# MLP up and embedding gate projections as seven half-size block products for eight, sums of weights on GpSimd

## The chip, the core and the metric

The kernel runs on one core of a Trainium2 chip. The metric is the device time of one execution in microseconds (us). Five engines work side by side, each through its own instructions in order, and they meet only at semaphores: TensorE (PE: matmuls into PSUM), VectorE (DVE), ScalarE (ACT), GpSimd (POOL) and SyncE (SP), which here only issues DMAs. PEld in a profile is TensorE's loading of weights.

## The reference

One step of an encoder layer over 512 prompt tokens and 32 sample tokens, 1024 features, all in float32:

```
h = rms_norm(x, g_mix) @ w_in                    # then a pooling branch and stick-breaking attention
x = x + merged @ w_out                           # merged: the two gated branches
x = x + square(relu(rms_norm(x, g_mlp) @ w_up)) @ w_down       # w_up 1024 x 4096, w_down 4096 x 1024
x = x + sigmoid(rms_norm(x, g_ple) @ w_ple_gate) * (p @ w_ple_proj)   # gate 1024 x 1024, proj 256 x 1024
y = rms_norm(x, g_final)                         # y, the new k and v rows and the pooling state go out
```

The change touches the third and fourth lines; everything up to `w_out` stays as it was.

## The kernel before

Activations lie features first: `xt` holds x as 8 feature blocks (KT) of 128 partitions by 544 tokens (TOK, in two halves of 272, HALF). A weight tile is 128 output features by 1024 inputs (512 KB), or 8 blocks of 128x128. Float32 accuracy comes from splitting each operand in two fp32r parts: ScalarE copies the tile to `w_hi` (L403), VectorE subtracts to get `w_lo` (L931), and each block product is three matmuls, hi by hi, hi by lo and lo by hi (`dense`, L662 to L668). A tile is so 8 blocks x 2 halves x 3 = 48 matmuls of 272 columns. `weights(t)` makes TensorE wait for a tile's `w_lo`; the splits run three tiles ahead (AHEAD) into a ring of four (W_RING).

The order is written out by hand on every engine. After the mixer come 8 tiles of `w_out`, then four chunks (CHUNKS) of 8 `w_up` tiles and 8 `w_down` tiles, then 8 gate tiles, each with an embedding projection of 12 matmuls behind it (`product`, L643 to L645), and the final norm. The normalizing factor `rn` is per token, so it is applied to a product and not before it; its sum of squares is a TensorE reduction (`stats`, L690), whose root ScalarE takes and VectorE refines (L959 to L964).

Around an `w_up` tile: VectorE multiplies the result by `rn` (L968), takes max(h,0)*h (L1199), ScalarE copies to `b_hi` (L601), VectorE makes `b_lo` (L1202). Around a `w_down` tile, VectorE adds the result to `xt` (`add_residual`, L1177). In the last chunk and in the `w_out` stage the new `xt` block is also split into `a_hi` (L407) and `a_lo` (L936), squared (L413) and summed (L946). A result takes two PSUM banks, a slot; there are four slots, and `take` makes TensorE wait until the slot's last result was read. The embeddings and `w_ple` are split in one go after the last chunk (L617, L619, L950, L953). In the gate stage each tile goes through sigmoid (L628), times the projection (L1227), add to `xt` (L1229), square and sum. GpSimd does nothing after the mixer. In the final stage VectorE scales `xt` eight times (L1234) and SyncE stores it.

## Time and profile before

| | us |
|---|---|
| three runs | 856.9, 860.54, 860.7 |
| median | 860.54 |
| span of the profiled execution | 858.6 |
| TensorE busy | 820.6 |
| VectorE busy | 437.6 |
| ScalarE busy | 290.6 |
| GpSimd busy | 71.9 |

The span is what the profile gives as that execution's time, from its first to its last instruction; it lies within the three runs. Line numbers are those of the kernel before. Times in timelines count from the start of the span.

### The profile page before, as it was taken

How to read it: one execution, taken by the hardware profiler on the slowest of the kernel's cores; microseconds unless marked ns; L12 is line 12 of the kernel's file. 1: busy time of each engine (PE TensorE's matmuls, PEld its weight loads, DVE VectorE, ACT ScalarE, POOL GpSimd, SP SyncE). 2: the span in 40 equal slices, each digit the busy share in tenths (PEclk: the TensorE clock that was granted, in tenths of full speed). 3: DMA queues.
4: the chain of work that ended last, by engine and by line, in shares of the span. 5: the costliest groups of instructions: out<-in, count | busy, mean ns of one | idle time of the engine just before them, and what ended most of it. 6: DMA issues, size and time to landing. Idle time of an engine off the chain costs nothing.

```text
span 858.6 us, 14955 instructions
## 1 busy us (share of the span) xinstructions
PE 820.6 (96%) x6328; PEld 808.8 (94%) x6328; DVE 437.6 (51%) x511; ACT 290.6 (34%) x337; POOL 71.9 (8%) x131
## 2 busy tenths in 40 slices
PE   4999999999996999999999999999999999999992
PEld 4999999999996989999999999999999999999992
DVE  7654454454445527655653355424553255556645
ACT  5254433424565443433221122212221122334311
POOL 6031040150240000000000000000000000000000
PEclk8999999999998989999999999999999999999996
DMA  6333131122220102521322222222222222221102
GB/s 216 106 96 123 63 113 51 67 105 74 72 79 30 70 26 74 173 86 63 108 93 95 90 82 73 98 98 73 96 89 84 98 75 79 95 97 42 59 1 104
DMA packets 22955, 73.27 MB, mean 85 GB/s; under 512 B 3329, under 2 KB 3329, under 8 KB 22913
## 3 DMA queue, kind: packets, MB, share of 16 engines
q1 hardware_dynamic: 19728, 67.38, 23.2%
q10 hardware_dynamic: 2928, 5.20, 1.8%
q8 instruction: 34, 0.56, 0.3%
q0 software_dynamic: 256, 0.06, 0.0%
q14 instruction: 9, 0.07, 0.0%
HBM read 68.12 MB, written 4.52 MB: 85 GB/s over the span
## 4 chain that ended last, share of the span: by engine, by line
PE 88%; DVE 7%; ACT 3%; issue 2%; DMA 0%; POOL 0%; DVEq 0%; SPq 0%; ACTq 0%
PE psum L662 26%; PE psum L668 26%; PE psum L665 26%; PE psum L715 3%; PE psum L643 2%; PE psum L645 2%; PE psum L644 2%; DVE a_lo L936 1%; ACT w_hi L403 1%; DVE w_lo L931 1%; DVE gates L1169 1%; DVE gates L1130 1%; DVE xt L1234 1%; PE psum L690 0%; DMA xt<-x_t 0%
## 5 line engine op out<-in xcount | busy, mean ns | idle before, releaser
L662 PE MATMUL psum<-a_hi,w_hi 128*128 128x272 f32 x1280 | 270.3, 293 | 12.3 <-DVE a_lo L936 10.9
L668 PE MATMUL psum<-a_hi,w_lo 128*128 128x272 f32 x1280 | 267.1, 290 | 0.0
L665 PE MATMUL psum<-a_lo,w_hi 128*128 128x272 f32 x1280 | 266.2, 290 | 0.0
L662 PEld LDWEIGHTS psum<-a_hi,w_hi 128*128 128x128 f32 x1280 | 202.9, 190 | 15.7 <-DVE a_lo L936 12.1
L665 PEld LDWEIGHTS psum<-a_lo,w_hi 128*128 128x128 f32 x1280 | 203.3, 190 | 0.0
L668 PEld LDWEIGHTS psum<-a_hi,w_lo 128*128 128x128 f32 x1280 | 202.2, 191 | 0.0
L931 DVE TENSOR_TENSOR w_lo<-raw,w_hi 128x1024 fp32r<-128x1024 f32 x119 | 148.3, 1246 | 75.9 <-ACT w_hi L403 74.9
L403 ACT ACTIVATE w_hi<-raw 128x1024 fp32r<-128x1024 f32 x119 | 124.9, 1050 | 131.3 <-PE psum L668 130.2
L662 PE MATMUL psum<-b_hi,w_hi 128*128 128x272 f32 x640 | 132.5, 288 | 1.2 <-DVE b_lo L1172 1.2
L668 PE MATMUL psum<-b_hi,w_lo 128*128 128x272 f32 x640 | 132.5, 288 | 0.0
L665 PE MATMUL psum<-b_lo,w_hi 128*128 128x272 f32 x640 | 131.9, 288 | 0.0
L662 PEld LDWEIGHTS psum<-b_hi,w_hi 128*128 128x128 f32 x640 | 100.6, 188 | 1.4 <-DVE b_lo L1172 1.4
L665 PEld LDWEIGHTS psum<-b_lo,w_hi 128*128 128x128 f32 x640 | 100.6, 189 | 0.0
L668 PEld LDWEIGHTS psum<-b_hi,w_lo 128*128 128x128 f32 x640 | 99.9, 189 | 0.0
L1177 DVE TENSOR_TENSOR xt<-psum,xt 128x544 f32<-128x544 f32 x40 | 29.0, 725 | 106.3 <-PE psum L668 106.3
L601 ACT ACTIVATE b_hi<-work 128x544 fp32r<-128x544 f32 x32 | 21.1, 659 | 142.2 <-DVE work L1199 142.2
L968 DVE TENSOR_TENSOR work<-psum,rn 128x544 f32<-128x544 f32 x32 | 23.2, 724 | 52.6 <-PE psum L668 52.5
L643 PE MATMUL psum<-b_hi 128*128 128x272 f32 (+4 forms) x102 | 32.6, 319 | 8.7 <-DVE gates L1021 5.5
L370 POOL TENSOR_SCALAR_AFFINE_SELECT work<-work 128x128 f32<-128x128 f32 x64 | 20.5, 354 | 211.4 <-DVE work L1000 120.7
L407 ACT ACTIVATE a_hi<-xt,vec 128x544 fp32r<-128x544 f32 x24 | 17.5, 747 | 56.8 <-DVE xt L1177 56.0
L1202 DVE TENSOR_TENSOR b_lo<-work,b_hi 128x544 fp32r<-128x544 f32 x32 | 23.2, 725 | 23.2 <-ACT b_hi L601 23.2
L645 PE MATMUL psum<-b_hi,b_lo 128*128 128x272 f32 (+4 forms) x102 | 32.2, 315 | 0.0
(144 smaller groups left out, 615.7 us busy)
## 6 DMA issues: line engine op xcount, KB each, us to landing
raw<-w_tiles SPq DMA_DIRECT2D x119, 512.0 KB, 3.2
xt<-x_t SPq DMA_DIRECT2D x8, 272.0 KB, 5.2
y_t<-xt SPq DMA_DIRECT2D x8, 272.0 KB, 2.1
k_t<-ev ACTq DMA_DIRECT2D x4, 272.0 KB, 2.1
v_t<-ev ACTq DMA_DIRECT2D x4, 272.0 KB, 3.8
gates<-w_ple ACTq DMA_DIRECT2D x1, 1024.0 KB, 7.3
gates<-p_t ACTq DMA_DIRECT2D x1, 544.0 KB, 3.6
raw<-w_tiles SPq DMA_DIRECT2D x2, 256.0 KB, 3.7
```

Of the source, the lines that this page charges most:

```text
L403: act.activation(w_hi[:, s, :, :].rearrange("p k c -> p (k c)"), raw[:, t % RAW_RING, :], ACT.Copy).then_inc(whi_done, 1)
L601: act.activation(cols(b_hi, k), work[:, (k % 2) * TOK:(k % 2 + 1) * TOK], ACT.Copy).then_inc(hhi_done, 1)
L643: pe.matmul(out, hi, rhi, start=first, stop=False, skip_group_check=True)
L645: return pe.matmul(out, lo, rhi, start=False, stop=last, skip_group_check=True)
L662: pe.matmul(base[:, h, :], w_hi[:, s, wk, :], cols(hi, k, h * HALF, (h + 1) * HALF), start=(q == 0), stop=False, skip_group_check=True)
L665: pe.matmul(base[:, h, :], w_hi[:, s, wk, :], cols(lo, k, h * HALF, (h + 1) * HALF), start=False, stop=False, skip_group_check=True)
L668: mm = pe.matmul(base[:, h, :], w_lo[:, s, wk, :], cols(hi, k, h * HALF, (h + 1) * HALF), start=False, stop=(q == len(ks) - 1), skip_group ...
L715: mm = pe.matmul(z, lhs[:, :], part[:, SOF + Z_OFF[c]:SOF + Z_OFF[c] + Z_LEN[c]], start=False, stop=(c == QB - 1), skip_group_check=True)
L931: dve.tensor_tensor(w_lo[:, s, :, :].rearrange("p k c -> p (k c)"), raw[:, t % RAW_RING, :], w_hi[:, s, :, :].rearrange("p k c -> p (k c)" ...
L968: return dve.tensor_tensor(halves(out), result(n) if banks is None else banks, halves(rn[:, :]), ALU.mult)
L1177: dve.tensor_tensor(halves(xt[:, m, :]), result(n), halves(xt[:, m, :]), ALU.add).then_inc(taken, 1)
L1202: dve.tensor_tensor(cols(b_lo, k), h, cols(b_hi, k), ALU.subtract).then_inc(hlo_done, 1)
```

## The change

Each 1024 by 256+256 piece of `w_up`, and each half of the gate, becomes a group. Its weight is cut in four quarters, A11, A12, A21, A22 (first index: half of the output features, second: half of the inputs), its input in four (half of the features by half of the tokens). Seven products of half size stand for eight. Their weight sides (SIDES) are three plain quarters with A11 among them, A12 and A22, and four sums S1 to S4; their input sides (OPERAND) are B11, B21, B22 and four differences. A product is 2 x 4 blocks x 3 = 24 matmuls of 272 columns, so a group has 168 where it had 192. There are eight groups for `w_up` (two a chunk, called even and odd here) and two for the gate; each gate group is followed by four projections.

What else moves: GpSimd forms S1 to S4 of each group (128x1024 adds, `sums`) from quarters that SyncE loads into eight buffers. Seven weight splits serve a group, where four tiles did. The products of a group accumulate in two PSUM slots, X and Y, and partial results are read between: ScalarE copies A11, S1, S2 and A22 into `h_of` (`copy_quarter`), VectorE adds S4, S3 and A12 to them (`add_quarter`). A half of the group's hidden features (128x1088) is then multiplied by `rn` (`scaled`), squared twice on ScalarE (`hidden_hi`) and split on VectorE (`hidden_lo`). The input sides are made in the `w_out` stage and in the last down stage by `operand_hi` and `operand_lo`, two of seven per block in blocks 0 to 3 and five in blocks 4 to 7. The first two down tiles take their inputs in four rounds. The embeddings are loaded late, and the loops over chunks are written out.

```diff
+SIDES = ("A11", "S1", "S2", "S4", "S3", "A12", "A22")
+NT1, B11, B21, B22, NT2, T3, T4 = range(7)
+OPERAND = (B11, NT1, NT2, B22, T3, B21, T4)
+IN_X = (True, False, True, False, True, False, True)
+OPENS = (True, True, False, False, False, True, False)
+BY_ACT = (True, True, True, False, False, False, True)
+LOADS = ("A11", "A21", "A22", "A12")
+UP_GROUPS = 2 * CHUNKS
...
+    def group(stage, g, pair, stat=None):
+        for s in range(T_UP):
+            seq.append(((stage, g, s), 2 * pair + (not IN_X[s]), BY_ACT[s]))
...
+            def freed(n):
+                old = n - RAW_BUFS
+                c, j = divmod(old, 16)
+                if c == CHUNKS:
+                    return t_group(UP_GROUPS, SIDES.index(("S4", "S3", "A22", "A12")[j]))
+                if j < 8:
+                    return t_group(2 * c + j // 4, SIDES.index(("S4", "S3", "A22", "A12")[j % 4]))
+                return t_down(c, j - 8)
...
+                pool.wait_ge(*landed["A21"])
+                pool.wait_ge(*landed["A22"])
+                if g:
+                    pool.wait_ge(wlo_done, t_group(g - 1, SIDES.index("S1")) + 1)
+                else:
+                    pool.wait_ge(yblo_done, 2)
+                pool.tensor_tensor(s_of[:, 0, :], w["A21"], w["A22"], ALU.add).then_inc(sum_done, 1)
+                pool.wait_ge(*landed["A11"])
+                pool.wait_ge(sum_done, 4 * g + 1)
+                if g:
+                    pool.wait_ge(wlo_done, t_group(g - 1, SIDES.index("S2")) + 1)
+                pool.tensor_tensor(s_of[:, 1, :], s_of[:, 0, :], w["A11"], ALU.add).then_inc(sum_done, 1)
+                pool.tensor_tensor(w["A21"], w["A21"], w["A11"], ALU.add).then_inc(sum_done, 1)
+                pool.wait_ge(*landed["A12"])
+                pool.wait_ge(sum_done, 4 * g + 3)
+                pool.wait_ge(wlo_done, t_group(g, SIDES.index("A11")) + 1)
+                pool.tensor_tensor(w["A11"], s_of[:, 1, :], w["A12"], ALU.add).then_inc(sum_done, 1)
...
+                of = 8 * nth + q
+                if q >= 2:
+                    act.wait_ge(ulo_done, of - 1)
+                act.activation(parts[:, first:first + 2, :], halves(xt[:, m, :]), ACT.Copy, scale=g[:, m:m + 1])\
+                   .then_inc(xg_done, 1)
+                square(q, (nth + 1) * KT, m)
+                act.wait_ge(t_done, of + 1)
+                if m < 4:
+                    act.activation(u_hi[:, NT1:B11 + 1, j, :], parts[:, P_NT1:P_B11 + 1, :], ACT.Copy)\
...
+            def copy_quarter(g, n, s):
+                act.wait_ge(full, n + 1)
+                half, token_half, sign = {"A11": (0, 0, 1.0), "S1": (1, 1, -1.0), "S2": (0, 1, 1.0),
+                                          "A22": (1, 0, -1.0)}[SIDES[s]]
+                act.activation(made(g, half, token_half), slot(n), ACT.Copy, scale=sign).then_inc(copied, 1)
+            def hidden_hi(g, half):
+                h = made_half(g, half)
+                act.wait_ge(rel_done, 2 * g + half + 1)
+                k = 4 * half + 2 * (g % 2)
+                act.activation(b_hi[:, k * TOK:(k + 2) * TOK], h, ACT.Square).then_inc(hhi_done, 1)
+                act.activation(h, h, ACT.Square).then_inc(hhi_done, 1)
...
+                    if g % 2 == 1 and s == 0:
+                        hidden_hi(g - 1, 1)
...
+                        act.wait_ge(hlo_done, 2 * g - 1 + s)
+                    if s == T_UP - 1:
+                        hidden_hi(g, 0)
+                    if BY_ACT[s]:
+                        copy_quarter(g, n, s)
...
+                        root(3)
+                        tables(SIGMOID)
+                        embedding_hi(0)
+                        embedding_hi(1)
+                    if g == 1 and s < 4:
+                        act.wait_ge(res_done, s + 1)
+                        square(s, 3 * KT, ORDER[s])
...
+                place_for(n)
+                out, op = slot(n), OPERAND[s]
+                for two in range(2):
+                    for k in range(KT // 2):
+                        if made_by is not None and two == 0:
+                            pe.wait_ge(ulo_done, made_by + 2 * k + (1 if op in (B11, NT1) else 2))
+                        for w_part, u_part in ((w_hi, u_hi), (w_hi, u_lo), (w_lo, u_hi)):
+                            mm = pe.matmul(out[:, two, :], w_part[:, t % W_RING, 2 * k + two, :],
+                                           u_part[:, op, k, :], start=(OPENS[s] and k == 0 and w_part is w_hi
+                                                                       and u_part is u_hi),
+                                           stop=(k == KT // 2 - 1 and w_part is w_lo), skip_group_check=True)
+                return mm
...
+                for ks, nth in (((0, 1), 1), ((4, 5), 2), ((2, 3), 3), ((6, 7), 4)):
+                    for q in range(2):
+                        t, n = t_down(c, q), NTH[("down", c, q)]
+                        if nth == 1:
+                            weights(t)
+                            place_for(n)
...
-            embeddings_lo()
-            dve.wait_ge(full, N_STAT2 + 1)
-            inverse_rms(result(N_STAT2), 3, taken)
-            for m in range(KT):
-                n, s = gate_result(m), gates[:, KT + m, :]
...
-                n = N_PLE + 2 * m + 1
-                dve.wait_ge(psig_done, m + 1)
+                    link(dve.scalar_tensor_tensor(out=parts[:, P_NT2, :], in0=parts[:, P_B22, :], scalar=-1.0,
+                                                  in1=parts[:, P_NT1, :], op0=ALU.mult, op1=ALU.subtract))
+                    link(dve.tensor_tensor(parts[:, P_T3, :], parts[:, P_B22, :], parts[:, P_B12, :], ALU.subtract))
+                    dve.scalar_tensor_tensor(out=parts[:, P_T4, :], in0=parts[:, P_NT2, :], scalar=-1.0,
...
+                c = made(g, half, token_half)
+                dve.wait_ge(copied, copied_count(NTH[(stage, g % UP_GROUPS, 2)]))
                 dve.wait_ge(full, n + 1)
-                dve.tensor_tensor(halves(s), result(n), halves(s), ALU.mult).then_inc(taken, 1)
-                dve.wait_ge(taken, n + 1)
-                dve.tensor_tensor(xt[:, m, :], xt[:, m, :], s, ALU.add).then_inc(res_done, 1)
-                add_square(m, 3 * KT)
-            dve.wait_ge(full, N_STAT3 + 1)
-            inverse_rms(result(N_STAT3), 4, taken)
+                dve.tensor_tensor(c, c, slot(n), op).then_inc(taken, 1)
...
+                stage = "up" if g < UP_GROUPS else "ple"
...
+                if relu:
+                    dve.scalar_tensor_tensor(out=h[:, half, :, :], in0=h[:, half, :, :], scalar=0.0, in1=rn_twice,
+                                             op0=ALU.max, op1=ALU.mult).then_inc(rel_done, 1)
+                else:
+                    dve.tensor_tensor(h[:, half, :, :], h[:, half, :, :], rn_twice, ALU.mult).then_inc(rel_done, 1)
...
+                k = 4 * half + 2 * (g % 2)
+                dve.wait_ge(hhi_done, 2 * (2 * g + half + 1))
+                dve.tensor_tensor(b_lo[:, k * TOK:(k + 2) * TOK], made_half(g, half),
...
+                    if s == 0 and g % 2 == 1:
+                        scaled(g - 1, 1, True)
+                    ahead(t_up(g, s))
+                    if s == 0 and g % 2 == 1:
+                        hidden_lo(g - 1, 1)
+                    if s == 2 and g == 0:
...
+                    if not BY_ACT[s]:
+                        add_quarter(g, NTH[("up", g, s)], s)
+                    if SIDES[s] == "A12":
+                        scaled(g, 0, True)
+                    if s == T_UP - 1:
+                        hidden_lo(g, 0)
...
+            def embedded(q):
+                m, g, n = ORDER[q], q // (KT // 2), NTH[("proj", q)]
+                h = (h_two if g else h_of)[:, m // 4, m % 2, :]
+                dve.wait_ge(psig_done, 2 * g + m // 4 + 1)
+                dve.wait_ge(full, n + 1)
+                dve.tensor_tensor(halves(h), slot(n), halves(h), ALU.mult).then_inc(taken, 1)
+                dve.wait_ge(taken, taken_count(n))
+                dve.tensor_tensor(xt[:, m, :], xt[:, m, :], h, ALU.add).then_inc(res_done, 1)
+                add_square(q, 3 * KT)
...
+                scaled(UP_GROUPS + g, 1, False)
+                ahead(t_ple(g, T_UP))
+                for q in range(KT // 2):
+                    embedded(KT // 2 * g + q)
+            statistics("stat3", 4)
```

ScalarE in the up stage. Before, a split and a copy alternate (`b_hi` is the hidden half that the down tiles read):

```order
L601 ACTIVATE b_hi<-work 128x544 [waits h_done]
L403 ACTIVATE w_hi<-raw 128x1024 [waits full,raw_in1]
L601 ACTIVATE b_hi<-work 128x544 [waits h_done]
L403 ACTIVATE w_hi<-raw 128x1024 [waits full,raw_in0]
L601 ACTIVATE b_hi<-work 128x544 [waits h_done]
L403 ACTIVATE w_hi<-raw 128x1024 [waits full,raw_in1]
```

Now, where an even group ends and an odd one begins (`h_of<-psum` copies A22 at the first place, A11 at the second):

```order
L859 ACTIVATE b_hi<-h_of 128x1088 [waits rel_done]
L860 ACTIVATE h_of<-h_of 128x1088
L852 ACTIVATE h_of<-psum 128x2x272 [waits full]
L635 ACTIVATE w_hi<-raw_more 128x1024 [waits full,sum_done]
L859 ACTIVATE b_hi<-h_of 128x1088 [waits rel_done]
L860 ACTIVATE h_of<-h_of 128x1088
L852 ACTIVATE h_of<-psum 128x2x272 [waits full,hlo_done]
L635 ACTIVATE w_hi<-raw_more 128x1024 [waits full,sum_done]
```

Two squares now stand before each of the two copies, and the second pair waits for VectorE's `rel_done`.

VectorE in the gate stage, before, from the first tile (`gates` is the gate):

```order
L931 TENSOR_TENSOR w_lo<-raw,w_hi 128x1024 [waits whi_done,dve_own]
L968 TENSOR_TENSOR gates<-psum,rn 128x544 [waits full]
L1227 TENSOR_TENSOR gates<-psum,gates 128x544 [waits full,psig_done]
L1229 TENSOR_TENSOR xt<-xt,gates 128x544 [waits taken]
L943 COPY work<-ev 128x544 [waits sq_done]
L931 TENSOR_TENSOR w_lo<-raw,w_hi 128x1024 [waits whi_done]
L968 TENSOR_TENSOR gates<-psum,rn 128x544 [waits full]
L1227 TENSOR_TENSOR gates<-psum,gates 128x544 [waits full,psig_done]
L1229 TENSOR_TENSOR xt<-xt,gates 128x544 [waits taken]
```

Now, from the last split before the first four projections; the four `w_lo` at the end belong to the second group's S4, S3, A12 and A22:

```order
L1282 TENSOR_TENSOR w_lo<-s_of,w_hi 128x1024 [waits whi_done]
L1625 TENSOR_TENSOR h_of<-psum,h_of 128x544 [waits full,psig_done]
L1627 TENSOR_TENSOR xt<-xt,h_of 128x544 [waits taken]
L1295 COPY work<-ev 128x544 [waits sq_done]
L1625 TENSOR_TENSOR h_of<-psum,h_of 128x544 [waits full,psig_done]
L1627 TENSOR_TENSOR xt<-xt,h_of 128x544 [waits taken]
L1298 TENSOR_TENSOR work<-work,ev 128x544 [waits sq_added,sq_done]
L1625 TENSOR_TENSOR h_of<-psum,h_of 128x544 [waits full,psig_done]
L1627 TENSOR_TENSOR xt<-xt,h_of 128x544 [waits taken]
L1298 TENSOR_TENSOR work<-work,ev 128x544 [waits sq_added,sq_done]
L1625 TENSOR_TENSOR h_of<-psum,h_of 128x544 [waits full,psig_done]
L1627 TENSOR_TENSOR xt<-xt,h_of 128x544 [waits taken]
```

The splits, which stood once in each tile, now stand behind four projections with their squares' sums.

## Rows read from the trace of the kernel before

**Rows 1.** The page, part 1: busy us, share of the span, instructions.

```profile
PE 820.6 (96%) x6328; PEld 808.8 (94%) x6328; DVE 437.6 (51%) x511; ACT 290.6 (34%) x337; POOL 71.9 (8%) x131
```

**Rows 2.** Stretches, one inside the MLP: length, each engine busy, clock, DMA.

```profile
440.00:490.00 50.00, 50.00 (x402) 50.00 (x401) 17.79 (x19) 9.88 (x10) 0.00 (x0) 1.00 0.28 95
```

**Rows 3.** Waits of TensorE: us in total, times, longest us.

```profile
PE psum L643 <- DVE b_lo L953: 1.6, 1, 1.6
```

**Rows 4.** Timeline, VectorE, a down stage: start us, length us, line, tile.

```profile
453.07 0.73 DVE L1177 TENSOR_TENSOR xt<-psum,xt 128x544 f32<-128x544 f32 x1 [3.69 <-PE psum L668]
...
483.14 0.72 DVE L1177 TENSOR_TENSOR xt<-psum,xt 128x544 f32<-128x544 f32 x1 [3.69 <-PE psum L668]
```

**Rows 5.** Groups by shape: count, busy us, mean ns, idle before.

```profile
L403 ACT ACTIVATE w_hi<-raw 128x1024 fp32r<-128x1024 f32 x119 | 124.9, 1050 | 131.3 <-PE psum L668 130.2 <-DMA raw<-w_tiles 0.9 <-issue 0.2
...
L931 DVE TENSOR_TENSOR w_lo<-raw,w_hi 128x1024 fp32r<-128x1024 f32 x119 | 148.3, 1246 | 75.9 <-ACT w_hi L403 74.9
...
L1177 DVE TENSOR_TENSOR xt<-psum,xt 128x544 f32<-128x544 f32 x40 | 29.0, 725 | 106.3 <-PE psum L668 106.3
...
L541 ACT ACTIVATE a_hi<-psum,vec 128x544 fp32r<-128x544 f32 x4 | 2.8, 709 | 3.5 <-PE psum L645 3.5
...
L413 ACT ACTIVATE ev<-xt 128x544 f32<-128x544 f32 x28 | 18.2, 649 | 16.7 <-DVE xt L1229 11.8 <-POOL work L337 2.4 <-DVE work L946 2.4
```

**Rows 6.** DMA issues: count, KB each, median us from issue to landing.

```profile
raw<-w_tiles SPq DMA_DIRECT2D x119, 512.0 KB, 3.2
```

**Rows 7.** Timeline, VectorE, end of the MLP and the refinement behind it.

```profile
777.79 0.72 DVE L1177 TENSOR_TENSOR xt<-psum,xt 128x544 f32<-128x544 f32 x1 [1.75 <-PE psum L668]
...
782.69 1.29 DVE L950 TENSOR_TENSOR b_lo<-gates,b_hi 128x1088 fp32r<-128x1088 f32 x1 [1.93 <-ACT b_hi L619]
...
788.99 0.73 DVE L963 TENSOR_TENSOR ev<-ev,work 128x544 f32<-128x544 f32 x1
```

**Rows 8.** Timeline, ScalarE, there and in the first root.

```profile
779.76 1.10 ACT L617 ACTIVATE b_hi<-gates 128x1088 fp32r<-128x1088 f32 x1
...
786.85 0.66 ACT L417 ACTIVATE ev<-work 128x544 f32<-128x544 f32 x1 [4.19 <-DVE work L959]
...
788.22 1.28 ACT L422 ACT_TABLE_LOAD   x1
```

**Rows 9.** Timeline, GpSimd, start of the kernel and mixer.

```profile
11.30 1.71 POOL L337 TENSOR_TENSOR work<-work,ev 128x544 f32<-128x544 f32 x1
...
109.64 1.15 POOL L350 TENSOR_TENSOR gates<-upad 128x573 f32<-128x573 f32 x1
...
110.88 2.28 POOL L350 TENSOR_TENSOR gates<-gates 128x571 f32<-128x571 f32 x1
```

**Rows 10.** Timeline, VectorE, at the same times.

```profile
10.20 4.94 DVE L936 SCALAR_TENSOR_TENSOR a_lo<-xt,vec,a_hi 128x544 fp32r<-128x544 f32 x3
...
109.63 2.53 DVE L1005 TENSOR_TENSOR b_lo<-work,b_hi 128x1280 fp32r<-128x1280 f32 x1 [1.46 <-ACT b_hi L465]
...
112.08 0.68 DVE L1088 TENSOR_TENSOR b_lo<-psum,b_hi 128x512 fp32r<-128x512 f32 x1
...
112.68 1.56 DVE L931 TENSOR_TENSOR w_lo<-raw,w_hi 128x1024 fp32r<-128x1024 f32 x1
```

**Rows 11.** Timeline, TensorE after idle: in brackets the idle before and its releaser.

```profile
269.94 0.59 PE L643 MATMUL psum<-b_hi 128*128 128x272 f32 x1 [5.54 <-DVE gates L1021]
...
786.24 0.39 PE L643 MATMUL psum<-b_hi 128*128 128x272 f32 x1 [1.55 <-DVE b_lo L953]
...
843.86 2.15 PE L690 MATMUL psum<-work,negone 128*128 128x272 f32 x4 [3.19 <-DVE work L946]
```

**Rows 12.** Stretches of 1 us after the first of these idles.

```profile
272.00:273.00 1.00, 0.96 (x4) 0.96 (x5) 0.55 (x1) 0.42 (x1) 0.00 (x0) 0.50 0.00 0
...
274.00:275.00 1.00, 0.54 (x5) 0.32 (x3) 0.45 (x1) 0.94 (x2) 0.00 (x0) 1.00 0.00 0
```

**Rows 13.** Timeline, VectorE, the tail.

```profile
839.20 0.72 DVE L968 TENSOR_TENSOR gates<-psum,rn 128x544 f32<-128x544 f32 x1 [3.00 <-PE psum L668]
```

More of the change, by code:

```diff
@@ L630, in _ @@
                     tables(LOG_EXP)
-                act.wait_ge(res_done, m + 1)
-                square(m, 3 * KT)
-            act.wait_ge(taken, taken_by(N_STAT3))
+                    for q in range(KT // 2, KT):
+                        act.wait_ge(res_done, q + 1)
+                        square(q, 3 * KT, ORDER[q])
+            act.wait_ge(taken, taken_count(NTH[("stat3",)]))
             root(4)
@@ new lines, in statistics, with group_of @@
+            def statistics(name, n_squares):
+                place_for(NTH[(name,)])
+                pe.wait_ge(sq_added, n_squares)
+                out = slot(NTH[(name,)])
+                for h in range(2):
+                    mm = pe.matmul(out[:, h, :], negone[:, :].bitcast(F32), acc[:, h * HALF:(h + 1) * HALF],
+                                   start=True, stop=True)
+                mm.then_inc(full, 1)
+            def group_of(stage, g, tiles, made_by=None, stat=None, n_squares=0):
+                for s in range(T_UP):
+                    product_of(tiles + s, NTH[(stage, g, s)], s, made_by).then_inc(full, 1)
+                    if s == 1 and stat:
+                        statistics(stat, n_squares)
@@ L912, in _ @@
                 mm.then_inc(full, 1)
-            take(N_STAT3)
-            pe.wait_ge(sq_added, 4 * KT)
-            stats(N_STAT3).then_inc(full, 1)
+            for g in range(2):
+                first = g == 0
+                group_of("ple", g, t_ple(g, 0), KT if first else None, "stat2" if first else None, 3 * KT)
+                for q in range(KT // 2):
+                    embedding(KT // 2 * g + q)
+            statistics("stat3", 4 * KT)
         @block.vector
@@ new lines, in _ @@
+            for g in range(2):
+                for s in range(T_UP):
+                    ahead(t_ple(g, s))
+                    if s == 2 and g == 0:
+                        statistics("stat2", 3)
+                        embedding_lo(0)
+                        embedding_lo(1)
+                    if not BY_ACT[s]:
+                        add_quarter(UP_GROUPS + g, NTH[("ple", g, s)], s)
+                    if SIDES[s] == "A12":
+                        scaled(UP_GROUPS + g, 0, False)
+                scaled(UP_GROUPS + g, 1, False)
+                ahead(t_ple(g, T_UP))
+                for q in range(KT // 2):
+                    embedded(KT // 2 * g + q)
```

560 lines of the change are left out of this document (378 added, 182 removed).

## The prediction, made before the result was known

> **What bounds the kernel now.** I read the page's part 1 first: TensorE is busy for 820.6 us of the span of 858.6, VectorE for half of it, GpSimd hardly [rows 1]. Then the stretches: in the MLP TensorE is busy for 50.00 of 50 us at clock 1.00, its higher level of 2.4 GHz [rows 2]. Its waits name little in the stages that change: 1.6 us for the embeddings' `b_lo` [rows 3]. The MLP is TensorE's alone. In a down stage two results that are five tiles apart are added at 453.07 and 483.14, so a tile takes 6.014 us and a matmul 125.3 ns [rows 4]. A tile needs 1.05 us of ScalarE and 1.25 of VectorE for its split [rows 5]; the gaps of those two are cover. Last I read what the two-input work of VectorE does beside GpSimd's, since the change brings GpSimd into stretches where it slept.
>
> **What goes.** `up` has 32 tiles = 1536 matmuls, then 8 groups of 168 = 1344: 192 fewer at 0.1253 give -24.05. The gate goes from 384 to 336: -6.0, which I book with its stage. A product is 24 x 0.1253 = 3.005 us, a group 21.04. The loads keep their volume; a quarter lands 3.2 us after its issue [rows 6], and eight buffers stand where two stood, so I cost loads at nothing, hidden by the products ahead. Splits become seven per 21 us on two engines, 1.05 and 1.25 each: 36 and 42% of a product's time, hidden too as long as nothing long stands ahead of one.
>
> **The first group: +2.4.** Its A11 takes a slot whose last `w_out` result (the eighth) VectorE must first have added: about 1.1 us by add and semaphores (0.73, [rows 4]). The operands of the last block come through copy, differences, split (0.71 to 0.73 each, [rows 5]) while GpSimd forms its first sums: 0.5. The root and three refinement steps (0.66 and 0.73, [rows 7, 8]) hold VectorE before the add of S4: A12 some 0.9 late. In sum 2.4, with bounds of 1.1 and 2.9.
>
> **The odd groups: 4 x 0.8 = +3.2.** ScalarE's order now puts two squares of 128x1088 ahead of the copies of A22 and A11. Such a pass takes 1.10 us [rows 8]. From the odd group's start: copy of A22 (0.71), VectorE's `scaled` (1.30), a `w_hi` and two squares, copy of A11 done at 6.7; S2 needs that slot at 6.01. So 0.75 to 1.25 a group; I take 0.8.
>
> **The down stages: 4 x 0.75 = +3.0.** Here VectorE meets GpSimd. When three `a_lo` of VectorE, normally 0.78 us each, meet GpSimd's add of 1.71, they take 4.94 [rows 9, 10]: together no faster than one after the other. At 109.63 VectorE's split takes 2.53 us, against about 1.5 for 1280 columns by its rate, beside an add of GpSimd of 1.15 [rows 9, 10]. But a split from PSUM (0.68) ran inside GpSimd's 2.28 undisturbed [rows 9, 10], so the two exclude each other where VectorE reads two SBUF inputs. In the stage the next even group's sums can begin when A22 lands, 0.5 + 3.2 = 3.7 to 3.95 us in. VectorE's split of the third down tile is due at 3.87, a tie. A sum of 1024 columns takes 1024/573 x 1.15 = 2.06. If GpSimd is first, the queue on VectorE is split 6.0 to 7.2, GpSimd again to 9.26, then `hidden_lo` (1.29, [rows 7]) to 10.5, where the third of the four rounds of the first two tiles wants it at 9.02 (1.5 tiles in): 1.5 lost. If VectorE is first, 0. I take the half: 3.0 in four chunks, bounds 0 and 6.0. "SBUF — State Buffer" of the Trainium skill, section "Who interferes with whom", says that the two engines share a port pair behind an exclusive lock, and that whoever starts first keeps it for the whole instruction. By that rule VectorE, 0.08 us ahead, would win, and the sum would be 3.0 lower, 859.5, still no change. The rows agree with the exclusion but not quite with the order: 109.63 (VectorE) stands against 109.64 (GpSimd), and it is GpSimd's that ran in its normal time [rows 9, 10].
>
> **The gate stage: +17.5.** I count from the end of the last down tile, 0.2 us before the add at 777.79 [rows 7]; from there the old kernel has 81.0 us to its end.
> - A11, S1, statistics (1.08, half of the 2.15 that its four matmuls take after the idle at 843.86, [rows 11]), S2, S4, S3 run without a gap to 16.1. The 1.6 us for the embeddings [rows 3] is gone.
> - S2 ends at 10.1, its copy and the two halves of the root (0.66, [rows 8]) at 12.33. Behind that VectorE has in order three refinement steps (0.73), two embedding splits (0.7), the split of A22 (1.24), the add of S4 (0.73). A12 needs that add, for its slot. GpSimd starts the second group's three sums at about 11.9, 2.06 each. In turns (sum from 11.9, step, sum, step, sum, step from 19.5, then the four others) the split of A22 ends at 22.8 and A12 starts at 23.55: 7.45 us idle. Without the collision ScalarE's table load (1.28, [rows 8]), embeddings and `w_hi` set it: 1.85.
> - After an idle of 5.54 us at 269.94 the clock was 0.50, its lower level of 1.2 GHz, still so at 272 to 273 and back at 1.00 by 274, some 3.3 us of work at half speed; after 1.55 us, at 786.24, matmuls kept their length [rows 11, 12]. So the idle of 7.45 costs half of 3.3, 1.65, more; one of 1.85 nothing.
> - A12 and A22 end at 31.2, four projections (12 x 0.1253 = 1.5 each) at 37.2, A11 of the second group at 40.2.
> - S1's slot needs the projection to be taken; that stands on VectorE behind the sum of squares of the one before it, and the square stands on ScalarE behind the copy of A11: idle 2.8.
> - S2 ends at 49.0. The split of S4 stands on VectorE behind all four projections (the order shown with the change), each with a trip to ScalarE and back (0.73 + 0.73 + 0.65 + 0.73, [rows 4, 5]): idle 6.4, then half a clock again, 1.65.
> - A22 ends at 69.05. What follows is serial: copy (0.71), `scaled` (1.30), sigmoid (1.10), the table load, then four times product, add, square, sum, 2.9 each: 14.75 to the last statistics, where the old tail had 4.9 from its last gate tile (0.2 before VectorE reads it at 839.20, [rows 13]) to 843.86. At 83.8 the statistics start; from there 14.75 to the end as before (858.6 - 843.86, [rows 11]).
> That is 98.55 against 81.0: +17.5, the 6.0 of the products counted. Bounds: +8.6 (no collision, which takes 5.6 of idle, and neither loss of the clock) and +22.6 (a third loss of it, and sums at the rate of the 544 columns in 1.71 us [rows 9], so 3.22 each and 3.5 more for three).
>
> **Sum.** -24.05 + 2.4 + 3.2 + 3.0 + 17.5 = +2.05 on the profiled execution's 858.6, which lies within the three runs, 1.9 below their median; on the median of 860.54 it gives 862.5. All low bounds give -24.05 + 1.1 + 3.0 + 0 + 8.6 = -11.3, all high ones -24.05 + 2.9 + 5.0 + 6.0 + 22.6 = +12.5: 849 to 873.
>
> **Rivals.**
> - Faster: GpSimd and VectorE hardly disturb each other in these shapes. For it: the split from PSUM that ran undisturbed, and 1.56 us for a split of 1024 columns at 112.68 with GpSimd at work until 113.16, against 1.25 alone [rows 5, 9, 10]. Against it: the 4.94 and the 2.53. It takes 5.6 and 1.65 from the gate stage and 3.0 from the down stages: 862.5 - 10.25 = 852.
> - Slower: GpSimd gets in first in every down stage. Place: VectorE's split of the third down tile; price 1.5 a chunk, so another 3.0; it decides once A22 lands before about 3.9 us into the stage. For it: 3.2 to landing and the near tie that GpSimd won. Against it: one late load, or one that waits behind another in SyncE's queue, moves the sums past the split. It gives 865.5, and with a third loss of the clock in the gate stage (after the idle of 2.8, a length that no row shows) 867.
> - The whole gain stays: all waits hidden, 30 us kept, 830. Against it stands the serial tail alone, which costs 10.
> - It doesn't do what it says: TensorE takes longer per matmul since operands now lie elsewhere. The same shapes ran at 125.3 ns wherever rows stand; I give it nothing of its own.
>
> **How the numbers follow.** Forecast (a tie in the down stages, the collision in the gate stage) 0.45, own range 858 to 866; the faster rival 0.20; the slower one 0.33; the whole gain 0.02. About 0.5%, 4.3 us, is what a measurement of this kernel can tell from no change. The faster rival lies below 856.2 almost whole, the slower one above 864.8 for the most part, the forecast between with a little on either side: faster 0.21, same 0.43, slower 0.36. The range of 8 in 10 goes from the faster rival's centre to the slower one's with a third loss and some more: 850 to 871.
>
> **What would show it.** Right: 24 matmuls in 3.0 us; in each odd group a wait of TensorE for ScalarE's copy of A11, some 0.8; in the first gate group an idle of about 7.5 before A12, ended by VectorE's add, with clock 0.50 behind it and GpSimd's adds beside stretched VectorE steps; idles near 2.8 and 6.4 in the second; 14.7 from the last gate product to the last statistics. Wrong: VectorE's splits at 1.25 beside GpSimd's sums, or any wait of several us inside the MLP, which I have nowhere: there each product's split has about 1.8 us to spare, and one late load would cost more than all my terms there.

## The result and the profile after

The changed kernel takes 873.41 us (median of 4 runs, 873.12 to 874.82), the one before 858.72 (4 runs, 856.88 to 860.70): ratio 1.0163, 95% interval 1.0128 to 1.0199. It is slower, by 1.6%; 862.5 in a range of 850 to 871 was forecast.

First the page, part 1, as [rows 1]:

```profile
PE 801.0 (92%) x6088; PEld 787.9 (90%) x6088; DVE 511.6 (59%) x537; ACT 372.5 (43%) x421; POOL 174.6 (20%) x171
```

TensorE runs 240 matmuls less and is busy for 19.6 us less; the span is 13.1 longer. The stages say where; their ends are read from TensorE's timeline, and the idle ahead of a stage's first matmul is counted with that stage.

| us | before | forecast | after |
|---|---|---|---|
| to the end of `w_out` (code not touched) | 391.8 | 391.8 | 388.5 |
| up and down stages | 385.8 | 370.3 | 378.3 |
| gate stage to the end | 81.0 | 98.5 | 104.9 |
| span | 858.6 | 860.6 | 871.7 |

The first line differs by how long the clock stood at 1.2 GHz in the mixer (up to there its mean is 0.97 before and 0.98 after); in the three kernels below that change nothing up to there it is 388.7, 389.0 and 392.6. So stages are compared. TensorE's timeline after idle, as [rows 11], answers to the forecast almost line by line:

```profile
396.61 0.57 PE L1190 MATMUL psum<-u_hi,w_hi 128*128 128x272 f32 x1 [7.95 <-DVE w_lo L1282]
...
429.67 0.36 PE L1190 MATMUL psum<-u_hi,w_hi 128*128 128x272 f32 x1 [1.77 <-ACT h_of L852]
...
520.94 0.37 PE L1190 MATMUL psum<-u_hi,w_hi 128*128 128x272 f32 x1 [0.55 <-ACT h_of L852]
...
769.88 0.39 PE L1190 MATMUL psum<-u_hi,w_hi 128*128 128x272 f32 x1 [1.79 <-DVE u_lo L1532]
...
794.51 0.56 PE L1190 MATMUL psum<-u_hi,w_hi 128*128 128x272 f32 x1 [7.96 <-DVE w_lo L1282]
...
814.02 0.36 PE L1190 MATMUL psum<-u_hi,w_hi 128*128 128x272 f32 x1 [2.46 <-DVE h_of L1625]
...
827.81 0.59 PE L1190 MATMUL psum<-u_hi,w_hi 128*128 128x272 f32 x1 [6.00 <-DVE w_lo L1282]
...
856.89 2.15 PE L1201 MATMUL psum<-work,negone 128*128 128x272 f32 x4 [8.61 <-DVE work L1298]
```

In order: before the first group; two of the four odd groups; inside A11, before A12, S1 and S4 of the gate stage; before the last statistics. Forecast were 1.1 for the first, 0.8 for the odd groups, nothing inside A11, and 7.45, 2.8, 6.4 and 8.75 for the last four. The first line is the miss.

There GpSimd makes the first group's sums:

```profile
376.90 2.40 POOL L599 TENSOR_TENSOR s_of<-raw,raw_more 128x1024 f32<-128x1024 f32 x1 [72.25 <-DMA raw_more<-w_tiles]
...
379.44 2.41 POOL L604 TENSOR_TENSOR s_of<-s_of,raw 128x1024 f32<-128x1024 f32 x1
...
381.81 2.59 POOL L605 TENSOR_TENSOR raw<-raw 128x1024 f32<-128x1024 f32 x1
...
384.53 2.43 POOL L609 TENSOR_TENSOR raw<-s_of,raw_more 128x1024 f32<-128x1024 f32 x1
```

And VectorE, as [rows 10], with one undisturbed step of a later block as the last row:

```profile
379.63 2.52 DVE L1537 TENSOR_TENSOR h_of<-h_of 128x272 f32<-128x272 f32 x1
...
382.18 2.51 DVE L1538 SCALAR_TENSOR_TENSOR h_of<-h_of 128x272 f32<-128x272 f32 x1
...
384.62 2.92 DVE L1298 TENSOR_TENSOR work<-work,ev 128x544 f32<-128x544 f32 x1
...
395.79 0.72 DVE L1520 TENSOR_TENSOR xt<-psum,xt 128x544 f32<-128x544 f32 x1
...
761.43 0.44 DVE L1537 TENSOR_TENSOR h_of<-h_of 128x272 f32<-128x272 f32 x1
```

The step at 761.43 takes 0.44 us; the two like it at 379.63 and 382.18 take 2.5, and the add at 384.62 2.92 for 0.72. With the step ahead of them (1.38 for 0.44 at 378.22) four small steps stood in VectorE's queue, and each waited for one whole sum of GpSimd. No semaphore makes them wait, so these two engines meet elsewhere than at semaphores too, unlike what the section on the core says. The block came 6.4 us late (6.97 us from add to add for a block of this kind in the last down stage, 13.41 here), and with it the add at 395.79, on whose slot A11 waits. The row at 396.61 names the split just ahead of that add; the add ended at 396.51.

In the down stages the same meeting cost nothing. GpSimd, then VectorE, in the third of them:

```profile
631.45 3.33 POOL L599 TENSOR_TENSOR s_of<-raw,raw_more 128x1024 f32<-128x1024 f32 x1 [29.93 <-DMA raw_more<-w_tiles]
```

```profile
631.29 1.22 DVE L1282 TENSOR_TENSOR w_lo<-raw_more,w_hi 128x1024 fp32r<-128x1024 f32 x1
...
633.56 2.37 DVE L1578 TENSOR_TENSOR b_lo<-h_of,b_hi 128x1088 fp32r<-128x1088 f32 x1 [1.05 <-ACT h_of L860]
```

The near tie was there: the stage's first matmul is at 627.41, VectorE's split began 3.88 us into it, the sum 4.04. The split, 0.16 ahead, kept its 1.22, and the sum took 3.33 for 2.40. `hidden_lo` then waited for the sum (2.37 for 1.29) and ended at 635.93, 0.5 before it was due. The rule from the Trainium skill ("SBUF — State Buffer", "Who interferes with whom") that whoever starts first keeps the ports agrees here. In the first and the fourth of these stages it went the same way, with the split 0.26 and 0.16 ahead; in the second a load landed a microsecond later, and the sum began at 5.02, behind the split.

In the gate stage the idle before A12 is about what was forecast (7.96 for 7.45), though the sums met other steps. GpSimd, then VectorE (the last refinement step, two embedding splits of 0.7, one weight split of 1.24):

```profile
784.28 2.85 POOL L599 TENSOR_TENSOR s_of<-raw 128x1024 f32<-128x1024 f32 x1 [23.19 <-DMA raw<-w_tiles]
...
789.88 2.81 POOL L605 TENSOR_TENSOR raw<-raw,raw_more 128x1024 f32<-128x1024 f32 x1
```

```profile
784.16 0.73 DVE L1307 SCALAR_TENSOR_TENSOR rn<-ev 128x544 f32<-128x544 f32 x1
784.92 5.58 DVE L1616 TENSOR_TENSOR b_lo<-raw_more,b_hi 128x544 fp32r<-128x544 f32 x2
...
790.42 3.36 DVE L1282 TENSOR_TENSOR w_lo<-raw_more,w_hi 128x1024 fp32r<-128x1024 f32 x1
```

The forecast had the sums taking turns with the three refinement steps. Their load landed later, the first began at 784.28, and the refinement, over at 784.89, kept its time; the turns fell on the three splits behind it.

Last the clock, in stretches of 2 us behind the idles of 7.95, 1.77, 1.79 and 2.46 (columns as in [rows 2]): 0.50, 1.00, 0.50, 0.50.

```profile
398.00:400.00 2.00, 2.00 (x11) 2.00 (x10) 1.97 (x2) 0.00 (x0) 2.00 (x2) 0.50 0.00 0
...
430.00:432.00 2.00, 2.00 (x18) 2.00 (x17) 1.59 (x3) 1.94 (x3) 0.00 (x0) 1.00 0.40 162
...
771.00:773.00 2.00, 2.00 (x11) 2.00 (x10) 1.19 (x3) 1.08 (x2) 0.00 (x0) 0.50 0.00 0
...
816.00:818.00 2.00, 2.00 (x10) 2.00 (x10) 0.00 (x0) 0.00 (x0) 0.00 (x0) 0.50 0.00 0
```

### The profile page after: what moved, and what is told of

It is laid out like the page before. It is cut to its first block, busy times and chain, and to the rows that moved or that the text cites. A ratio compares the mean times of both kernels' runs of the same rounds, so it can differ in the third digit from the quotient of the medians.

```text
span 871.7 us, 14287 instructions
## 1 busy us (share of the span) xinstructions
PE 801.0 (92%) x6088; PEld 787.9 (90%) x6088; DVE 511.6 (59%) x537; ACT 372.5 (43%) x421; POOL 174.6 (20%) x171
## 3 DMA queue, kind: packets, MB, share of 16 engines
q1 hardware_dynamic: 20304, 68.99, 23.9%
## 4 chain that ended last, share of the span: by engine, by line
PE 67%; DVE 18%; ACT 9%; issue 4%; DMA 0%; POOL 0%; DVEq 0%; SPq 0%; ACTq 0%
PE psum L1190 19%; PE psum L962 14%; PE psum L968 13%; PE psum L965 13%; DVE w_lo L1282 4%; PE psum L1015 2%; PE psum L943 2%; PE psum L945 1%; PE psum L944 1%; ACT w_hi L627 1%; ACT h_of L829 1%; DVE u_lo L1543 1%; DVE xt L1520 1%; ACT w_hi L635 1%; DVE a_lo L1288 1%
## 5 line engine op out<-in xcount | busy, mean ns | idle before, releaser
L1190 PE MATMUL psum<-u_hi,w_hi 128*128 128x272 f32 x560 | 167.5, 299 | 29.7 <-DVE w_lo L1282 21.9
L1190 PE MATMUL psum<-u_lo,w_hi 128*128 128x272 f32 x560 | 165.9, 296 | 0.0
L1190 PE MATMUL psum<-u_hi,w_lo 128*128 128x272 f32 x560 | 165.8, 296 | 0.0
L962 PE MATMUL psum<-a_hi,w_hi 128*128 128x272 f32 x640 | 137.2, 296 | 11.2 <-DVE a_lo L1288 10.1
L1190 PEld LDWEIGHTS psum<-u_hi,w_hi 128*128 128x128 f32 x560 | 109.9, 196 | 31.8 <-DVE w_lo L1282 22.5
L968 PE MATMUL psum<-a_hi,w_lo 128*128 128x272 f32 x640 | 133.9, 291 | 0.0
L965 PE MATMUL psum<-a_lo,w_hi 128*128 128x272 f32 x640 | 133.6, 291 | 0.0
L962 PEld LDWEIGHTS psum<-a_hi,w_hi 128*128 128x128 f32 x640 | 101.6, 191 | 14.3 <-DVE a_lo L1288 11.0
L1190 PEld LDWEIGHTS psum<-u_lo,w_hi 128*128 128x128 f32 x560 | 109.8, 196 | 0.1
L1190 PEld LDWEIGHTS psum<-u_hi,w_lo 128*128 128x128 f32 x560 | 109.6, 196 | 0.0
```

The lines of the kernel that those rows point to most:

```text
L962: pe.matmul(base[:, h, :], w_hi[:, s, wk, :], cols(hi, k, h * HALF, (h + 1) * HALF), start=(opens and q == 0), stop=False, skip_group_chec ...
L965: pe.matmul(base[:, h, :], w_hi[:, s, wk, :], cols(lo, k, h * HALF, (h + 1) * HALF), start=False, stop=False, skip_group_check=True)
L968: mm = pe.matmul(base[:, h, :], w_lo[:, s, wk, :], cols(hi, k, h * HALF, (h + 1) * HALF), start=False, stop=(closes and q == len(ks) - 1), ...
L1190: mm = pe.matmul(out[:, two, :], w_part[:, t % W_RING, 2 * k + two, :], u_part[:, op, k, :], start=(OPENS[s] and k == 0 and w_part is w_hi ...
```

## The experiments

Each kernel is the changed one with the edit shown. "MLP" and "gate" are the second and third line of the table above, from the profile of that run, which is of one execution, not of the median one.

| | median us | ratio to before (95%) | MLP | gate |
|---|---|---|---|---|
| before | 858.6 to 859.4 | | 385.8 | 81.0 |
| changed | 873.4 | 1.0163 (1.0128, 1.0199) | 378.3 | 104.9 |
| all sums narrow | 855.5 | 0.9960 (0.9934, 0.9986) | 367.4 | 95.2 |
| first sums narrow | 862.8 | 1.0050 (1.0031, 1.0069) | 367.4 | 102.8 |
| gate order | 864.4 | 1.0063 (1.0039, 1.0086) | 378.0 | 92.6 |
| odd groups' order | 869.7 | 1.0134 (1.0105, 1.0163) | 374.2 | 105.0 |
| first sums early | 878.9 | 1.0237 (1.0183, 1.0290) | 377.5 | 103.1 |
| second gate sums late | 870.2 | 1.0110 (1.0069, 1.0150) | 378.0 | 98.7 |
| all five orders | 857.5 | 0.9975 (0.9949, 1.0000) | 374.5 | 85.1 |
| up groups only | 845.8 | 0.9857 (0.9833, 0.9882) | 373.4 | 80.2 |
| same, sums on VectorE | 848.6 | 0.9881 (0.9857, 0.9905) | 377.4 | 80.3 |
| same, sums fill gaps | 846.0 | 0.9858 (0.9836, 0.9879) | 373.1 | 80.2 |
| same, next sums sooner | 847.6 | 0.9863 (0.9843, 0.9883) | 374.5 | 81.2 |
| same, copy first | 845.5 | 0.9855 (0.9838, 0.9873) | 372.6 | 80.3 |

**What GpSimd's sums cost.** Two kernels take the length of the sums away and leave their waits: in all groups (shown), and in the first two (`if g < 2` for `if True`). They leave out 960 of the 1024 columns of each such sum.

```diff
+                c = slice(0, 64 if True else D_MODEL)
-                pool.tensor_tensor(s_of[:, 0, :], w["A21"], w["A22"], ALU.add).then_inc(sum_done, 1)
+                pool.tensor_tensor(s_of[:, 0, c], w["A21"][:, c], w["A22"][:, c], ALU.add).then_inc(sum_done, 1)
...
+            link(pool.memset(s_of[:, :, :], 0.0))
```

> GpSimd's sums of all groups run over 64 columns instead of 1024, with the same waits and signals (the other 960 columns of each sum are left out, so S1 to S4 are not the sums of weights there); the price of GpSimd beside VectorE is taken away, everything else stays. The changed kernel had 873.4 us, with 8.1 us of idle before the first group, half a clock behind it, and 8.0 of idle before A12 of the first gate group. Theory (GpSimd's adds and VectorE's two-input work exclude each other, and that makes the first group and A12 late): the first idle falls to about 1.1, the one before A12 to about 1.9, the two stretches at half clock behind them go, some 18 us in all: about 855. Rival (the operands' chain between ScalarE and VectorE, and the order in the gate stage, are as long without GpSimd): 4 us or less, 869 or more.

> As the kernel with all sums narrow, but only those of the first two up groups run over 64 columns (960 columns of each of their sums are left out). Theory: the first idle falls from 8.1 to about 1.1 and the stretch at half clock behind it goes, about 10 us: 863, and the gate stage stays as it was, with 8.0 before A12. Rival (the chain of the operands alone makes the first group late): the idle stays above 5, 870 or more.

Measured: 855.5 and 862.8, both as the theory had it. With all narrow, GpSimd, VectorE and TensorE in turn:

```profile
384.42 0.32 POOL L600 TENSOR_TENSOR s_of<-raw,raw_more 128x64 f32<-128x64 f32 x1 [64.97 <-DMA raw_more<-w_tiles]
```

```profile
386.33 0.44 DVE L1540 TENSOR_TENSOR h_of<-h_of 128x272 f32<-128x272 f32 x1
```

```profile
397.16 0.36 PE L1193 MATMUL psum<-u_hi,w_hi 128*128 128x272 f32 x1 [0.86 <-issue]
...
772.19 0.36 PE L1193 MATMUL psum<-u_hi,w_hi 128*128 128x272 f32 x1 [0.99 <-issue]
...
783.57 0.36 PE L1193 MATMUL psum<-u_hi,w_hi 128*128 128x272 f32 x1 [2.07 <-DVE w_lo L1285]
```

A sum takes 0.32 us, VectorE's step its 0.44, and the idles before the first group, in A11 and before A12 fall to 0.86, 0.99 and 2.07. The up and down stages lose 10.9 us, all of it in the first two groups, since both kernels have 367.4 there. The gate stage loses 9.7, of which 7.6 are owed to its own sums (102.8 with only the first ones narrow). The other 2.1 are no price of the first sums that these runs show: in that kernel the clock stayed at 1.00 behind the idle of 2.46, where the changed one lost it.

**The order in the gate stage.**

```diff
+                    if g == 1 and s < 2:
+                        for q in (2 * s, 2 * s + 1):
+                            act.wait_ge(res_done, q + 1)
+                            square(q, 3 * KT, ORDER[q])
...
-                    if g == 1 and s < 4:
-                        act.wait_ge(res_done, s + 1)
-                        square(s, 3 * KT, ORDER[s])
...
+                    if g == 1 and s < 2:
+                        embedded(2 + s)
+                        add_square(1 + s, 3 * KT)
...
-                for q in range(KT // 2):
-                    embedded(KT // 2 * g + q)
+                if g == 0:
+                    embedded(0)
+                    embedded(1)
+                    add_square(0, 3 * KT)
```

> Same work as the changed kernel, only the order in the gate stage differs: on VectorE the splits of the second group's weights stand between the four projections instead of behind them, and a square's sum stands one projection later; on ScalarE the squares stand before the copies of A11 and S1. Theory (the idles of 2.5 and 6.0 in the second gate group come from the order on VectorE and ScalarE): both go, and the two stretches at half clock behind them (1.6 and 2.2): about 12 us, 861. Rival (they come from GpSimd's sums or from the projections themselves): 4 us or less, 869 or more.

The stage is 12.3 us shorter, as the theory said (the median fell by 9.0; the profiled execution, 861.4, is among the fastest of this kernel's eight, 861.1 to 868.5, and where the others lost time no profile shows). Of TensorE's waits there only two above 2 us are left, the one before A12 and the one before the statistics:

```profile
794.74 0.57 PE L1191 MATMUL psum<-u_hi,w_hi 128*128 128x272 f32 x1 [7.96 <-DVE w_lo L1283]
...
844.84 2.15 PE L1202 MATMUL psum<-work,negone 128*128 128x272 f32 x4 [8.61 <-DVE work L1299]
```

**The odd groups.**

```diff
-                    if g % 2 == 1 and s == 0:
-                        hidden_hi(g - 1, 1)
...
                         copy_quarter(g, n, s)
+                    if g % 2 == 1 and s == 0:
+                        hidden_hi(g - 1, 1)
```

> Same work, one order differs: in each odd up group ScalarE copies A11 before it squares the other half of the group before. Theory (the copy behind two squares causes the waits of 1.8 and three times 0.55 at S2): they go, 3.4 to 4.3 us: 869.5. Rival (the squares only move their lateness to the copy of S1 and so to S4, or the hidden half comes late in the down stage): no change, 872 to 875.

All four waits are gone and the stages are 4.1 us shorter: the theory.

**Moving the sums.**

```diff
+            act.wait_ge(yblo_done, 2)
+            for n in range(4):
+                act.dma_start(raw_buf(n), w_tiles[T_MLP + n, :, :]).then_inc(raw_sem(n), 16)
...
+                if g == 0:
+                    pool.wait_ge(ulo_done, KT)
```

> Same work; the first up group's quarters are loaded some 70 us earlier, by ScalarE's queue, into buffers that are free then, so that GpSimd makes S1 to S3 of it ahead of the w_out stage; S4 and the second group's sums wait until VectorE has made all operands. Theory (the first group is late only because GpSimd's full sums fall on VectorE's operand work): with full sums as much is won as with narrow ones (862.8), 861 to 864, with an idle of about 1 before the first group. Rival (the sums cost as much wherever VectorE works, so they only move to the attention branch's end or to the second group): 868 or more.

Slower by 5.4 than the changed kernel: the rival. VectorE, then TensorE:

```profile
321.00 2.17 DVE L1524 TENSOR_TENSOR gates<-gates 128x544 f32<-128x544 f32 x1
...
406.31 8.93 DVE L1294 TENSOR_TENSOR w_lo<-raw_more,w_hi 128x1024 fp32r<-128x1024 f32 x3 [3.65 <-ACT w_hi L644]
```

```profile
348.92 0.78 PE L974 MATMUL psum<-b_hi,w_hi 128*128 128x272 f32 x2 [3.27 <-DVE b_lo L1527]
...
397.56 0.36 PE L1202 MATMUL psum<-u_hi,w_hi 128*128 128x272 f32 x1 [0.86 <-issue]
...
406.88 0.44 PE L1202 MATMUL psum<-u_hi,w_hi 128*128 128x272 f32 x1 [2.12 <-issue]
...
421.52 0.57 PE L1202 MATMUL psum<-u_hi,w_hi 128*128 128x272 f32 x1 [3.81 <-DVE w_lo L1294]
```

The sums now meet the attention branch's adds (2.17 for 0.72); TensorE waits 3.27 in the first tile of `w_out`, where the longest wait of the changed kernel was 1.42, with the clock at 0.50 behind it, and `w_out` ends at 396.5 for 388.5. The idle before the first group is 0.86, but the second group's sums meet three splits (8.93 for 3.7), and S2 (2.12) and A12 (3.81) wait for what is queued behind them.

```diff
-                    pool.wait_ge(wlo_done, t_group(g - 1, SIDES.index("S1")) + 1)
+                    pool.wait_ge(wlo_done, t_group(g - 1, SIDES.index("A22" if g > UP_GROUPS else "S1")) + 1)
```

> Same work; GpSimd's first sum for the second gate group waits for VectorE's split of A22 of the first one, and so starts behind the refinement and the embeddings' splits. Theory: the idle before A12 falls from 8.0 to the 2.1 that it had with narrow sums, and the stretch at half clock behind it goes: about 7.5 us, 866. Rival (the sums then come late for S1 of the second gate group, or meet the adds and the scaled halves): under 3 us, 870 or more.

The median fell by 3.2 only, to the rival's 870. But the gate stage, where alone the edit acts, is 6.2 us shorter, 1.3 less than expected; in the profiled execution `w_out` ended 4.1 us later (392.6 for 388.5), ahead of the edit. The idle before A12 falls to 1.58, and two waits of 1.44 appear behind it, since the sums now meet the adds and the scaling of the first group (the scaling at 798.84 takes 2.75 for 1.29):

```profile
791.95 0.36 PE L1190 MATMUL psum<-u_hi,w_hi 128*128 128x272 f32 x1 [1.58 <-DVE w_lo L1282]
...
803.30 0.39 PE L943 MATMUL psum<-b_hi,w_hi 128*128 128x272 f32 x1 [1.44 <-ACT h_of L852]
...
808.02 0.36 PE L1190 MATMUL psum<-u_hi,w_hi 128*128 128x272 f32 x1 [1.44 <-DVE h_of L1625]
```

So the sums do meet the adds and the scaled halves, as the rival said, at a smaller price than it gave.

Together with the tail's shorter chain (each square's sum one projection later) these orders give:

> Same work; the early first sums, the later sums of the second gate group, the two other orders (copy of A11 before the squares in odd groups; splits between the projections in the gate stage) together, and in the tail each square's sum one projection later. Theory (the places are independent, so the gains add): 10.6 + 7.5 + 9.0 + 3.7 and about 2 of the tail from 873.4: 840 to 842, faster than the kernel before. Rival (they overlap, above all the two in the gate stage): 846 to 852.

857.5, not 840 to 842, and beyond the rival's 846 to 852 too. The gate stage did add up (85.1: 19.8 shorter), the first sums did not: `w_out` ends at 396.3, as it does with them alone.

**The up groups alone.** The gate stage of before, behind the new up groups with the order of ScalarE's copy mended:

```diff
-    group("ple", 0, 0, "stat2")
...
+    names = [("gate", 0), ("stat2",), ("proj", 0)]
+    for m in range(1, KT):
+        names += [("gate", m), ("proj", m)]
...
-                        operand_lo(1, q)
+                        dve.scalar_tensor_tensor(out=cols(a_lo, m), in0=xt[:, m, :], scalar=g_ple[:, m:m + 1],
...
+                dense(slot(n), t % W_RING, [(k, k) for k in ORDER], A,
```

> The up groups stay seven products, with ScalarE's copy of A11 ahead of the squares (869.7 us alone); the gate stage, its embeddings and the last down stage's operands are again as before the change (a_hi, a_lo, eight gate tiles), and GpSimd has no sums there. Theory: the changed gate stage costs 104.9 us where the old one took 81.0, so 23 to 24 us come back: 845 to 848, faster than the kernel before by 1.5%. Rival (part of the gate stage's length is a debt of the last down stage, which stays): 852 to 858.

845.8, faster than both. From `w_out` to the last statistics only these waits of over half a microsecond are left, of TensorE:

```profile
397.85 0.56 PE L1164 MATMUL psum<-u_hi,w_hi 128*128 128x272 f32 x1 [7.87 <-DVE w_lo L1252]
...
771.84 0.39 PE L917 MATMUL psum<-b_hi 128*128 128x272 f32 x1 [1.53 <-DVE b_lo L1593]
```

**The first group once more.** Four kernels more try to win back its 8 us.

```diff
+                if q == 6:
+                    dve.tensor_tensor(s_of[:, 0, :], first["A21"], first["A22"], ALU.add).then_inc(sum_done, 1)
...
+            pool.wait_ge(taken, taken_count(NTH[("up", 0, 3)]))
```

> As the kernel with seven products in the up groups alone, but the first group's four sums are made by VectorE itself, in its own order (two ahead of the last two splits of the w_out stage, two behind its last operand), and GpSimd's first sum waits until VectorE has added S4 of the first group. Theory (a sum by GpSimd holds VectorE for its whole 2.4 us and more, one by VectorE only for 1.24): the idle before the first group falls from 8.1 to 2.5 to 4 us, and the gain over that kernel is 4 to 7 us: 839 to 843. Rival (VectorE is the limit there, whoever makes the sums, since it has no time to spare in the w_out stage): 2 us or less.

```profile
394.94 0.56 PE L1165 MATMUL psum<-u_hi,w_hi 128*128 128x272 f32 x1 [5.01 <-DVE w_lo L1253]
...
429.71 0.57 PE L1165 MATMUL psum<-u_hi,w_hi 128*128 128x272 f32 x1 [3.31 <-ACT h_of L848]
```

2.8 us slower than the one before it, where the theory had 4 to 7 less and the rival up to 2 less. VectorE's sum takes 1.22 us and the idle fell to 5.0, not to 2.5 to 4; GpSimd's sums for the second group then came late, and its S2 waits 3.31.

```diff
+                add_residual(N_OUT + q, ORDER[q])
+                if q == 5:
+                    dve.tensor_tensor(s_of[:, 0, :], first["A21"], first["A22"], ALU.add).then_inc(sum_done, 1)
...
                 ahead(T_OUT + q)
-                add_residual(N_OUT + q, ORDER[q])
                 operand_lo(0, q)
...
+            pool.wait_ge(wlo_done, t_group(0, SIDES.index("S3")) + 1)
```

In the kernel with the sums sooner the last line waits for `(sum_done, 4)`.

> As the kernel with seven products in the up groups alone and VectorE's own sums for the first group, with another order on VectorE in the w_out stage: each result is added to x first, and the split (and S1, S2 one block earlier) fills the time in which ScalarE scales the block; GpSimd's first sum, for the second group, waits for the split of S3 instead of the add of S4. Theory (VectorE's free time there is the wait for ScalarE, and GpSimd's late sums cost the 3.3 us at S2 of the second group): the idle before the first group falls from 5.2 to 2 or 3, the later wait to 1 or less: 839 to 842. Rival (GpSimd's sums, moved forward by some 10 us, meet the refinement of the factor and cost there what they save): 845 or more.

> The same, but GpSimd's sums of the second group begin as soon as VectorE's four are made, some 5 us earlier, so that they meet the splits of S4, S3 and A12 and end before or with the refinement. Theory: the order of events decides, and meeting the splits costs the first group 2 to 4 us of idle before S4 or S3, 842 to 845. Rival (the splits have time to spare there): as the other one or 1 us better.

846.0 and 847.6: the rival of the first, and neither theory nor rival of the second: with the sums sooner S4 and S3 hardly wait, but the wait before A12 is 5.49 instead of 3.25. The idle ahead of the group is 1.2 and 0.9, but in the first of the two ScalarE and TensorE show where the rest went:

```profile
399.12 1.06 ACT L631 ACTIVATE w_hi<-raw 128x1024 fp32r<-128x1024 f32 x1 [4.11 <-DVE raw L1538]
```

```profile
391.30 0.36 PE L1165 MATMUL psum<-u_hi,w_hi 128*128 128x272 f32 x1 [1.17 <-issue]
...
400.79 0.46 PE L1165 MATMUL psum<-u_hi,w_hi 128*128 128x272 f32 x1 [2.28 <-issue]
...
414.86 0.57 PE L1165 MATMUL psum<-u_hi,w_hi 128*128 128x272 f32 x1 [3.25 <-DVE w_lo L1253]
```

ScalarE waited 4.11 us for VectorE's last sum ahead of a split, with the copy of A11 queued behind it; and A12 waited for the refinement. One order more:

```diff
+                    if g or s:
                         ahead(t_up(g, s))
...
                         copy_quarter(g, n, s)
+                    if g == 0 and s == 0:
+                        ahead(t_up(g, s))
```

> As the kernel whose first sums fill VectorE's free time (846.0 us, idles of 1.3, 2.3 and 3.3 in the first group, the last two each followed by a clock of 0.50), with one order changed: in the first group ScalarE copies A11 before it splits S4, whose sum VectorE makes last. Theory (the idle of 2.3 before S2 is ScalarE's copy of A11 standing behind a split that waits for that sum): it goes, and its half clock, some 3 to 4 us of the up and down stages: 370 there instead of 373.1, 842 to 843.5. Rival (S4's split then comes later by as much, and S4 waits for it): no change of that stage within 1 us.

```profile
391.35 0.36 PE L1168 MATMUL psum<-u_hi,w_hi 128*128 128x272 f32 x1 [0.93 <-issue]
...
414.33 0.56 PE L1168 MATMUL psum<-u_hi,w_hi 128*128 128x272 f32 x1 [6.25 <-DVE w_lo L1256]
```

```profile
406.77 2.78 DVE L1280 TENSOR_TENSOR ev<-ev,work 128x544 f32<-128x544 f32 x1
...
409.59 2.75 DVE L1281 SCALAR_TENSOR_TENSOR rn<-ev 128x544 f32<-128x544 f32 x1
```

The wait of 2.28 is gone and the one before A12 has grown from 3.25 to 6.25: the rival's 372.6 us, but not for its reason, since S4 doesn't wait. A12 begins at 414.33 for 414.86, so what was won ahead of it is waited for there. The second group's sums stand beside the refinement (2.78 and 2.75 for 0.73 each), behind which the add of S4 is queued. No order that was tried with full sums brings the idles of the first two groups below 6.7 us (1.17 + 2.28 + 3.25).

## Why the prediction was wrong

- **What bounds, what goes:** right. A matmul of the new products took 0.126 us (0.9 us more in the up groups), and 240 matmuls went.
- **The first group, +2.4: the step that failed.** It priced GpSimd's sums beside the last operands at 0.5. The narrow sums put their price at 10.9: 7.1 of idle, and the half clock and a longer wait in the second group behind it. The exclusion was in the rows ([rows 9, 10]) and in the forecast for two other places, but here it was not worked out in turns, as in the gate stage: one sum for each of VectorE's short steps. (Its three terms also add up to 2.5, not 2.4.)
- **The odd groups, +3.2:** right; mending the order gave 4.1. Three of the four waits are 0.55; the first, 1.77, is 0.56 once the first sums are narrow. The steps that were listed add up to 5.97, not to the 6.7 that was used; the difference had no row.
- **The down stages, +3.0:** the low bound, 0. The tie was forecast, half of it was booked, and VectorE was first in all four, in three of them by 0.16 to 0.26 us.
- **The gate stage, +17.5:** 23.9. Its four idles are right within 0.6, that of 7.45 partly by luck: the sums began too late for the three refinement steps and took turns with three other steps instead. Missing are the wait of 1.79 in A11 for the operands of block 3, which GpSimd's S4 had made late (0.99 with narrow sums), and the clock: lost four times for twice, 1.6 to 2.2 us each by the matmuls at half speed, also after waits of 1.79 and 2.46, between the 1.55 and 5.54 of [rows 11].
- **The sum:** 8.0 too little in the up and down stages and 6.4 in the gate stage; the stretch ahead of them was 3.3 shorter. The range failed since its upper end took a meeting of GpSimd and VectorE at 6.0 us only in the down stages, where it was 0, and at 0.5 where it was 10.9.

## What to carry to other kernels

Work handed to an idle engine is free only if that engine shares nothing with the one that feeds the bound; price a meeting of GpSimd's long adds and VectorE's short steps as one long add per step, at every place where they can meet, by drawing their turns. A saving in products pays in a long row of alike stages (up: 24 us saved, 12.4 kept) and not in a short one at the end, where the serial steps around it are laid bare (gate: 6 saved in products, yet 24 longer, and still 4 longer with every order mended). And a sum, split or copy that is moved takes its queue with it: look at what stands behind it before what stands beside it.
